# Reordering the recurrent mixer's head-pair loop: pieces of filling work, transposes, and the first staged store

**Trace summary.** How to read it: one execution, slowest core, us unless ns; L and a number is a source line. 1 busy time by engine, 2 the same in 40 slices (tenths; PEclk the granted TensorE clock), 3 DMA queues, 4 the chain that set the end, 5 groups by cost and what they waited for, 6 DMA issues and landing times.

```text
span 2438.4 us, 33711 instructions
## 1 busy us (share of the span) xinstructions
PE 2369.0 (97%) x12944; PEld 1919.9 (79%) x12944; DVE 1371.6 (56%) x1562; ACT 659.9 (27%) x1064; POOL 787.0 (32%) x420
## 2 busy tenths in 40 slices
PE   7999999999999999899999999999999999999997
PEld 6788878877888788787787788888878787777775
DVE  7744474446435643776548655445441387657766
ACT  5311121122113111433233211111122445114541
POOL 2311231132113114113465333333334445422164
PEclk9999999999999999999999999999999999999998
DMA  3211211111111114645434111111114343211123
GB/s 147 61 53 51 72 52 53 53 64 58 53 61 61 52 52 152 225 144 177 171 126 153 55 44 50 43 52 43 52 60 141 118 123 99 71 63 35 35 78 112
DMA packets 61904, 205.22 MB, mean 84 GB/s; under 512 B 6240, under 2 KB 10464, under 8 KB 61152
## 3 DMA queue, kind: packets, MB, share of 16 engines
q1 hardware_dynamic: 40560, 138.76, 18.2%
q10 hardware_dynamic: 21232, 64.80, 7.2%
HBM read 167.36 MB, written 36.18 MB: 83 GB/s over the span
## 4 chain that ended last, share of the span: by engine, by line
PE 86%; DVE 9%; ACT 2%; DVEq 1%; issue 1%; DMA 0%; POOL 0%; ACTq 0%; POOLq 0%
PE psg L481 10%; PE psg L476 9%; PE psg L480 9%; PE psg L615 6%; PE psg L608 6%; PE psg L613 6%; PE psa L707 1%; PE psg L1189 1%; PE psg L1182 1%; PE psg L1187 1%; PE psb L694 1%; PE psg L1226 1%; PE psg L1232 1%; PE psg L1230 1%; PE psb L703 1%; PE psa L543 1%
## 5 line engine op out<-in xcount | busy, mean ns | idle before, releaser
L401 POOL CAST whi<-wraw 128x1024 fp32r<-128x1024 f32 (+1 forms) x176 | 191.5, 1088 | 1430.7 <-PE psg L608 540.1
L403 POOL TENSOR_TENSOR wlo<-wraw,whi 128x1024 fp32r<-128x1024 f32 (+1 forms) x176 | 458.0, 2602 | 25.4 <-issue 0.2
L481 PE MATMUL psg<-xhi,wlo 128*128 128x512 f32 x1008 | 400.7, 397 | 0.0
L476 PE MATMUL psg<-xhi,whi 128*128 128x512 f32 x1008 | 397.6, 394 | 2.7 <-POOL wlo L403 1.3
L480 PE MATMUL psg<-xlo,whi 128*128 128x512 f32 x1008 | 397.9, 395 | 0.0
L615 PE MATMUL psg<-xhi,wlo 128*128 128x512 f32 x640 | 261.3, 408 | 0.0
L608 PE MATMUL psg<-xhi,whi 128*128 128x512 f32 x640 | 259.2, 405 | 0.0
L613 PE MATMUL psg<-xlo,whi 128*128 128x512 f32 x640 | 258.4, 404 | 0.0
L476 PEld LDWEIGHTS psg<-xhi,whi 128*128 128x128 f32 x1008 | 189.2, 188 | 50.5 <-issue 4.2
L480 PEld LDWEIGHTS psg<-xlo,whi 128*128 128x128 f32 x1008 | 189.2, 188 | 48.3 <-issue 0.7
L481 PEld LDWEIGHTS psg<-xhi,wlo 128*128 128x128 f32 x1008 | 189.2, 188 | 44.1
(11 more groups left out here) (612 smaller groups left out, 4813.2 us busy)
## 6 DMA issues: line engine op xcount, KB each, us to landing
wraw<-w SPq DMA_DIRECT2D x224, 512.0 KB, 3.6
later_scratch<-stage ACTq DMA_DIRECT2D x40, 512.0 KB, 2.6
xres<-xt ACTq DMA_DIRECT2D x4, 1024.0 KB, 10.7
RV<-later_scratch SPq DMA_DIRECT2D x4, 1024.0 KB, 11.2
RG<-later_scratch SPq DMA_DIRECT2D x4, 1024.0 KB, 5.8
later_scratch<-rstage ACTq DMA_DIRECT2D x8, 512.0 KB, 2.6
mgr<-later_scratch ACTq DMA_DIRECT2D x8, 512.0 KB, 3.6
mgt<-later_scratch ACTq DMA_DIRECT2D x8, 512.0 KB, 4.5
```

What stands on the lines that cost most here:

```text
L401: pool.tensor_copy(whi[:, u, 0:width], wraw[:, u, 0:width])
L403: pool.tensor_tensor(wlo[:, u, 0:width], wraw[:, u, 0:width], whi[:, u, 0:width].bitcast(F32), ALU.subtract).then_inc(w_ready, 1)
L476: mm = pe.matmul(ps[:, cols], whi[:, slot, w_cols], rhs_hi(k, cols), start=(k == 0), stop=False)
L481: mm = pe.matmul(ps[:, cols], wlo[:, slot, w_cols], rhs_hi(k, cols), start=False, stop=(k == kts - 1))
```

**Old kernel.**

| | us |
|---|---|
| median of 3 runs | 2440.16 |
| lowest, highest | 2439.35, 2443.62 |
| profiled execution, its own time | 2440.16 |
| its span in the profile | 2438.4 |
| TensorE matmuls busy in the span | 2369.0 (97%) |
| VectorE busy | 1371.6 (56%) |
| ScalarE busy | 659.9 (27%) |
| GpSimd busy | 787.0 (32%) |
| share of the chain that ended last on TensorE | 86% |

**Task.**

```python
def first_block(x, ...):
    hn = rms_norm(h, norm_mix_pre[l])
    p = hn @ w_in[l]                       # all mixers' and gates' columns
    p_rw, p_ret, g_rw, g_ret = _split(p, IN_SIZES)
    y_rw = rwkv7_mixer(p_rw, ...)
    ...

def rwkv7_mixer(p, mu, w0, w2, a0, a2, g2, k_k, k_a, r_k, lnx_w, lnx_b):
    p = p + (token_shift(p) - p) * mu
    r, k, v, wd, ad, gd = _split(p, RW_SIZES)
    ...
    kk = kk / jnp.maximum(jnp.sqrt(jnp.sum(kk * kk, axis=-1, keepdims=True)), 1e-12)
    ...
    def step(S, inp):
        r_t, k_t, v_t, w_t, kk_t, a_t = inp
        sa = jnp.einsum('bhvk,bhk->bhv', S, -kk_t)
        S = (S * w_t[:, :, None, :]
             + sa[..., None] * (kk_t * a_t)[:, :, None, :]
             + v_t[..., None] * k_t[:, :, None, :])
        y = jnp.einsum('bhvk,bhk->bhv', S, r_t)
        return S, y
    ...
    bonus = jnp.sum(r * k * r_k.reshape(H, N), axis=-1, keepdims=True) * v
    return (y + bonus).reshape(B, T, RW_WIDTH) * g
```

**Patch.**

- In the preparation the pieces of later projections are dealt out anew: 10 instead of 36 ahead of the transposes that spread the factor (they wait for `hd_exp`), 22 instead of 14 ahead of the bonus sums, 51 instead of 33 ahead of the first scores. The sum, 83, stays.
- In each group the transposes of the masked scores now come before the product with the values, which is written to another PSUM bank. A wait for its eviction in the first level is dropped.
- VectorE's masked copies of the transposes wait for TensorE instead of ScalarE; ScalarE takes the high part of the scores first, and its copies of the transposes wait for VectorE's (`tr_dve`).
- The first later projection of a pair, which VectorE scaled from PSUM into `stage` ahead of the groups, is now copied by ScalarE from PSUM into `stage` (`put_first`), scaled there in place by VectorE in levels 1 and 2 of the first group (`staged_half`), and stored in level 3. The second projection moves from levels 3 and 4 of the first group to 4 and 5.

```diff
--- before.py
+++ after.py
@@ -634,13 +634,13 @@
                     product(B_RW + RW_B * i + 3, T_RW + j, 1, j % 2, 8 * i + 1 + j // 2, lambda k, c, s=hi: s[:, c],
                             lambda k, c, s=lo: s[:, c], kts=1, col=(j - 3) * P, first=(j == 3),
                             other=flat(psb) if j == 4 else None)
-                fill(36)
+                fill(10)
                 pe.wait_ge(sem("hd_exp"), 2 * i + 1)
                 spread(TM).then_inc(sem("hd_rep"), 1)
-                fill(14)
+                fill(22)
                 pe.wait_ge(sem("rk_prod"), i + 1)
                 sum_rows(psb, M_BLK, TM).then_inc(sem("bonus_sum"), 1)
-                fill(33)
+                fill(51)
                 pe.wait_ge(sem("rw_prep"), i + 1)
                 for g in range(GROUPS):
 
@@ -669,18 +669,17 @@
                         mm.then_inc(sem("tr_full"), 1)
                     fill(6)
 
-                    pe.wait_ge(sem("sc_out"), 16 * i + 4 * g + 4)
-                    pe.wait_ge(sem("tr_act"), 8 * i + 2 * g + 2)
-                    for q in range(4):
-                        mm = pe.matmul(bank[3][:, q * CH:q * CH + CH], SC[:, q, 384:512], VT[:, q, :],
-                                       start=True, stop=True)
-                    mm.then_inc(sem("dv_full"), 1)
-                    fill(5)
-
                     pe.wait_ge(sem("at_unit"), 4 * i + g + 1)
                     for q in range(4):
                         mm = pe.transpose(bank[2][:, q * P:q * P + P], SC[:, q, 0:P], m(M_ID))
                     mm.then_inc(sem("x_full"), 1)
+                    fill(5)
+
+                    pe.wait_ge(sem("tr_act"), 8 * i + 2 * g + 2)
+                    for q in range(4):
+                        mm = pe.matmul(bank[1][:, q * CH:q * CH + CH], SC[:, q, 384:512], VT[:, q, :],
+                                       start=True, stop=True)
+                    mm.then_inc(sem("dv_full"), 1)
                     fill(5)
 
                     for lv in range(1, LEVELS):
@@ -696,8 +695,6 @@
                         mm.then_inc(sem("x_full"), 1)
                         fill(5)
                         pe.wait_ge(sem("x_out"), 20 * i + 5 * g + lv)
-                        if lv == 1:
-                            pe.wait_ge(sem("z_full"), 4 * i + g + 1)
                         if lv < LEVELS - 1:
                             for q in range(4):
                                 mm = pe.matmul(bank[3][:, q * P:q * P + P], MT[:, q, :], XM[:, q, :],
@@ -1425,6 +1422,15 @@
                     if half:
                         mm.then_inc(g_free[f % 2], 1)
 
+                def staged_half(half):
+
+                    cols = slice(half * HALF, (half + 1) * HALF)
+                    if half == 0:
+                        v.wait_ge(g_free[0], 8 * i + 6)
+                    mm = tt(stage[:, cols], stage[:, cols], factor[:, cols], MUL)
+                    if half:
+                        mm.then_inc(sem("first_normed"), 1)
+
                 def mixed(j, buf, raw):
 
                     v.wait_ge(sem("sh_a"), 3 * i + j + 1)
@@ -1480,8 +1486,6 @@
                 v.memset(ST[:, 0, :], 0.0)
                 v.wait_ge(sem("bonus_sum"), i + 1)
                 tt(BON[:, :], flat(psb), V[:, :], MUL).then_inc(sem("rw_prep"), 1)
-                for half in range(2):
-                    normed_half(0, half)
                 for g in range(GROUPS):
                     msk = mat[:, M_STRICT:M_STRICT + 2, :].rearrange("p a b -> p (a b)").unsqueeze(1
                                                                                     ).broadcast_to([P, 2, 256])
@@ -1492,13 +1496,14 @@
                     v.drain()
                     tt(SC[:, :, 0:P], SC[:, :, 0:P], many(M_ID, 4), ADD).then_inc(sem("at_unit"), 1)
                     for t2 in range(2):
-                        v.wait_ge(sem("tr_act"), 8 * i + 2 * g + t2 + 1)
+                        v.wait_ge(sem("tr_full"), 8 * i + 2 * g + t2 + 1)
                         for c in range(2):
                             rows = slice(c * CH, c * CH + CH)
-                            v.tensor_copy(
+                            mm = v.tensor_copy(
                                 SC[rows, 2 * t2:2 * t2 + 2, :].rearrange("p h (k x) -> p h k x", k=2)[
                                     :, :, :, 256 + c * CH:256 + c * CH + CH],
                                 bank[t2][rows, 0:256].rearrange("p (k h d) -> p h k d", k=2, h=2))
+                        mm.then_inc(sem("tr_dve"), 1)
                     v.drain()
                     tt(MT[:, :, :], SC[:, :, 0:P], many(M_LOW0T, 4), MUL)
                     v.wait_ge(sem("x_full"), 24 * i + 6 * g + 1)
@@ -1510,8 +1515,10 @@
                         v.wait_ge(sem("x_full"), 24 * i + 6 * g + 1 + lv)
                         tt(XM[:, :, :], bank[2].rearrange("p (q c) -> p q c", q=4), many(M_LVL + lv, 4), MUL
                            ).then_inc(sem("x_out"), 1)
-                        if lv in (3, 4):
-                            normed_half(2 * g + 1, lv - 3)
+                        if g == 0 and lv in (1, 2):
+                            staged_half(lv - 1)
+                        if lv in ((3, 4) if g else (4, 5)):
+                            normed_half(2 * g + 1, lv - (3 if g else 4))
                         v.wait_ge(sem("mt_full"), 20 * i + 5 * g + lv)
                         v.tensor_copy(MT[:, :, :], bank[0].rearrange("p (q c) -> p q c", q=4)
                                       ).then_inc(sem("mt_dve"), 1)
@@ -2220,6 +2227,12 @@
                     s.dma_start(later_d[bass.ds(LATER * i + f, 1)].rearrange("a p t -> (a p) t"), stage[:, :]
                                 ).then_inc(sem(f"stored{b}"), 16)
 
+                def put_first():
+                    s.wait_ge(sem("stored1"), 80 * i + 16)
+                    s.wait_ge(g_full, T_RW + RW_T * i + 7)
+                    act(stage[:, :], psg[0][:, :], CP).then_inc(g_free[0], 1)
+
+                s.wait_ge(sem("pp_ready"), i + 2)
                 def mixed(j, buf, raw):
                     act(buf[:, :], raw[:, :], IDN, scale=pp[:, 10 + j:11 + j]).then_inc(sem("sh_a"), 1)
 
@@ -2245,26 +2258,31 @@
                 s.wait_ge(sem("yrw_stored"), 16 * i + 16)
                 act(EN[:, :], CS[:, :], EXP, scale=C0)
                 act(SG[:, :], SG[:, :], EXP, scale=-C0).then_inc(sem("exp_ready"), 1)
-                store_later(0)
+                put_first()
                 for g in range(GROUPS):
+                    s.wait_ge(sem("at_unit"), 4 * i + g + 1)
+                    act(ATH[:, :, :], SC[:, :, 0:P], CP).then_inc(sem("at_hi"), 1)
                     for t2 in range(2):
 
-                        s.wait_ge(sem("tr_full"), 8 * i + 2 * g + t2 + 1)
+                        s.wait_ge(sem("tr_dve"), 8 * i + 2 * g + t2 + 1)
                         act(VT[:, 2 * t2:2 * t2 + 2, :], bank[t2][:, 256:384].rearrange("p (h d) -> p h d", h=2), CP)
                         act(Z[:, 2 * t2:2 * t2 + 2, 0:CH], bank[t2][:, 384:512].rearrange("p (h d) -> p h d", h=2), CP
                             ).then_inc(sem("tr_act"), 1)
-                    s.wait_ge(sem("at_unit"), 4 * i + g + 1)
-                    act(ATH[:, :, :], SC[:, :, 0:P], CP).then_inc(sem("at_hi"), 1)
                     s.wait_ge(sem("dv_full"), 4 * i + g + 1)
-                    act(Z[:, :, CH:P], bank[3][:, 0:256].rearrange("p (q d) -> p q d", q=4), CP
+                    act(Z[:, :, CH:P], bank[1][:, 0:256].rearrange("p (q d) -> p q d", q=4), CP
                         ).then_inc(sem("z_full"), 1)
                     s.wait_ge(sem("z_full"), 4 * i + g + 1)
                     act(ZH[:, :, :], Z[:, :, :], CP).then_inc(sem("z_ready"), 1)
                     for lv in range(1, LEVELS - 1):
                         s.wait_ge(sem("m_full"), 16 * i + 4 * g + lv)
                         act(M[:, :, :], bank[3].rearrange("p (q c) -> p q c", q=4), CP).then_inc(sem("m_act"), 1)
-                        if lv == 4:
+                        if g == 0 and lv == 3:
+                            s.wait_ge(sem("first_normed"), i + 1)
+                            store_later(0)
+                        if g and lv == 4:
                             store_later(2 * g + 1)
+                    if g == 0:
+                        store_later(1)
                     s.wait_ge(sem("g0_full"), 4 * i + g + 1)
                     act(G0[:, :, :], bank[3].rearrange("p (q c) -> p q c", q=4), CP).then_inc(sem("g0_ready"), 1)
                     for t2 in range(2):
```

**Forecast.** TensorE was taken to bound the stretch, its fixed order meeting results not yet there. 2440 us plus 13 (wait for the factor, net), 5 (groups) and 1 (later stores) gave 2459 us, between 2449 and 2468, with chance 0.92 of slower.

**After the run.** Run time went up by 1.3%.

The changed kernel takes 2474.12 us (2473.2 to 2476.04), the kernel before, in the same runs, 2441.89 us: 32 us slower, a ratio of 1.0134 with a 95% interval of 1.0115 to 1.0151. The span of the profiled execution went from 2438.4 to 2470.0 us, by 31.6 us.

A forecast was written before the change was run, and what follows sets the result against it.

The forecast's parts named there:

- the main mechanism: Preparation: with 26 of 36 pieces moved behind the factor's transposes, TensorE arrives at 316.4 and waits about 5.9 us a pair.
- The step that failed: Preparation: wait for the factor, 5.9 us, less the old 2.6 us wait, +3.3 us a pair, +13 us over four.
- The term for the groups: Product with the values waits for ScalarE's copies, which wait for VectorE's: 0.2 to 0.4 us, sixteen times, say +5 us.
- The term for the staged product: Staged product and first mask moves start only VectorE earlier, where TensorE doesn't wait; later stores may add 1 us in all.

**Why the prediction fell short.**

The forecast was slower, 2459 us between 2449 and 2468. It was slower, 2474.1 us. The direction and the main mechanism were right; the size was not. The sum began at 2440 us and the kernel before took 2441.89 in these runs, so about 13 of the 15 us that are missing lie in the terms of the sum.

**The main cause: the transposes that spread the normalising factor of the keys were moved ahead of most of the work that hid their wait.** This dealing of the pieces (the matmuls of later projections) alone, put into the old kernel, cost 17 us, and the old dealing put back into the changed kernel gave 19.6 of its 32 us back. The forecast had it, and sized the wait well: 5.9 us a pair for the factor, less the 2.6 us of the old wait for the bonus product. With 10 pieces instead of 36 ahead of the transposes, TensorE waits 5.6 us a pair for VectorE, 22.4 us in all, and the old wait of 10.2 us ahead of the scores goes. The forecast was a net +13 us. With the wait filled by matmuls that nobody reads, the four preparations (each from its token sums to the first scores) took 136.40 us against 123.36 before: +13.0. As changed they took 143.81 us: +20.4.

**The step that failed: the wait was priced as idle time alone.** The sum took each matmul behind the wait at its old price, and so put +13 us where +20.4 were measured. The granted clock fell in the wait and was at 0.50, 1.2 GHz, for 4.8 us behind it in the second pair: eight transposes went from 1.04 to 1.97 us and pieces from 0.23 to 0.43 us apart. Filling the wait with matmuls that nobody reads kept the clock at 1.00 and took 7.4 us off the four preparations and 9.0 us off the kernel. This is the largest part of what was missing. The Trainium skill, "TensorE: Matmul & The Clock Gate", section "What's actually happening", says that a gate halves TensorE's clock when it has been idle; the trace agrees, with 0.50 behind 5.6 us of waiting.

**The term for the groups was too small.** In each group ScalarE's copies of the transposes were made to wait for VectorE's, and the product of the scores with the values for ScalarE's: forecast 0.2 to 0.4 us a group, sixteen times (3.2 to 6.4 us, put as 3 to 7), say +5 us. The new order alone made a group 39.8 us instead of 39.3, 0.48 us sixteen times, 7.7 us in the trace, and the kernel 8.1 us slower. The list of TensorE's waits shows 0.2 us of this each time, because it counts from the modelled end of the last matmul. By the starts in one group, TensorE could have gone on at about 399.95 us and did at 400.34, 0.39 us later, and the product itself took about 0.1 us longer to issue (0.92 against 0.81 us).

**The term for the staged product was too small.** The first later projection of a pair is now copied into `stage` and scaled there by VectorE in the first group. The forecast was that this move costs nothing, as TensorE doesn't wait there, and that the later stores add 1 us in all. Measured: the first group of a pair takes 41.0 us, the others 39.8, so 1.2 us four times, 4.8 us. With the old dealing and the new order of the groups, first groups at full clock took 39.8 us where this projection was still scaled from PSUM ahead of the groups, and 41.0 where it was staged. TensorE did wait: the first half of the multiply took 2.79 us when it began 0.15 us after GpSimd's split of a weight block, the second 0.68 us without one, and TensorE waited 0.9 us for the eviction behind the first. It was so in all twelve pairs of the three kernels that stage it. The Trainium skill, "SBUF — State Buffer", section "Who interferes with whom", says that a VectorE instruction with two inputs in SBUF and a GpSimd instruction that reads SBUF contend, and that the order of issue decides which of them waits. The trace agrees: 2.79 against 0.68 us, both inputs in SBUF. No run moved the multiply away from the split, so it is shown that the staged product costs these 4.8 us, and that the split is the reason is read off the trace.

**What balances.** Wait +13.0, clock +7.4, groups +7.7, staged product +4.8 make 32.9 us. Less 1.6 us that the kernel before lost once to a lowered clock (first group of its last pair, 40.95 us against 39.3) this is 31.3, beside 31.6 in the spans.

**What gained nothing.** Behind the factor, VectorE's chain in the second pair met no GpSimd split any more: two multiplies went from 2.06 and 3.42 us to 1.22 each, and the bonus product was done at 344.8 us. TensorE came to the scores, which need it, only at 352.7 us.

**What to carry to other kernels.**

Filling work belongs ahead of each wait for a result that comes late, as much of it as covers the wait; dealing the same pieces out differently cost 17 us here without one more instruction. Price a wait of TensorE like the 5.6 us here as its length (+13.0 us over the four pairs, net of the old wait) and add what the lower clock behind it costs (+7.4). Before an instruction with two inputs in SBUF is put into a tight chain on VectorE, look in the trace for what GpSimd does at that time.

**What the runs showed of the hardware.**

The waits of up to 2.6 us for the bonus product, too, were followed by a lowered clock, but not each time. In the kernel before it happened in one pair of four, at the start of its groups. By stretches (length, TensorE busy and matmuls, granted clock, DMA share, GB/s), the wait for the bonus product and the scores behind it:

```profile
801.28:803.84 2.56, 0.01 (x1) 1.00 0.00 0
803.84:805.00 1.16, 1.16 (x10) 1.00 0.00 0
805.00:807.50 2.50, 2.50 (x12) 0.51 0.53 210
```

The clock fell 1.2 us after the wait had ended. The same wait was followed by a longer first group in two pairs of four in the old kernel with the new group order alone, and in three of four in the changed kernel with the old dealing put back (43.50, 42.31 and 42.14 us, the fourth 41.00). In the three kernels without this wait (the changed one, the one with the wait for the factor filled, and the old one with the new dealing alone) the first group was equally long in all four pairs, to 0.04 us. Behind the wait of 5.6 us the stretch from the transposes of the factor to the bonus sums was slow in all eight pairs of the two kernels that had it: 7.41 to 8.80 us, against 6.06 with the wait filled. So behind a wait of 2.6 us the same instructions took 1.1 to 2.5 us more in some pairs and not in others; what decides it is not shown.
